# A two-layer encoder on one core: tiles moved to other start addresses within a partition of SBUF

## The chip, the cores and the metric

The kernel runs on 1 core of one Trainium2 chip. The metric is the device time of one execution in microseconds (us). All inputs, weights and outputs are float32. TensorE (PE) multiplies, VectorE (DVE), ScalarE (ACT) and GpSimd (POOL) do the rest, SyncE (SP) issues most of the loads.

## The reference, cut to what matters

```python
for l in range(2):                      # x: (1, 512, 1024)
    x = x + 0.5 * swiglu(rmsnorm(x, ffn1_norm[l]), ffn1_wg[l], ffn1_wu[l], ffn1_wd[l])
    h = rmsnorm(x, mix_norm[l])
    x = x + (even_mixer(h, ...) if l % 2 == 0 else odd_mixer(h, ...))
    x = x + 0.5 * swiglu(rmsnorm(x, ffn2_norm[l]), ffn2_wg[l], ffn2_wu[l], ffn2_wd[l])
return rmsnorm(x, final_norm)

def swiglu(x, wg, wu, wd):              # wg, wu: (1024, 2816), wd: (2816, 1024)
    return (jax.nn.silu(x @ wg) * (x @ wu)) @ wd
```

The even mixer is differential attention beside a 2-D neighbourhood attention; the odd one an RG-LRU beside a latent attention. Both have one input and one output projection. Nothing of this is changed.

## The kernel before, in words

Activations lie channel by token: 8 tiles of 128 channels by 512 tokens. Weights stream in as units of 128 x 2048 values (1 MB) into two slots of `raw`, loaded by SP. Each float32 operand of a product is split into a high part (ACT copies it to the type float32r) and a low part (DVE subtracts), and each product is three matmuls, hi by hi, hi by lo and lo by hi, in the helper `three` (L357 to L361). Its second argument is the stationary operand (the weights, 128 x 128, loaded into TensorE by LDWEIGHTS), its fourth the moving one. In the profile's names `ps<-tmh,wh` reads: into PSUM, moving tile `tmh`, stationary tile `wh`. The order of the work on each engine is written out by hand, with semaphores between the engines.

There are four feed-forward blocks (`ffn_pe`, L909, with f = 0 to 3). Each has three stages on TensorE:

- **Up**: three pairs of gate and up units in the plain way (`ffn_up_pe`, L467). The moving tiles are `xgh[:, k, :]` and `xgl[:, k, :]`, 512 columns each, so 288 matmuls a block.
- **Products**: the other eight pairs (RP = 8, NS = 3) by a Strassen-Winograd scheme. `prods_pe` (L551) runs the 14 steps of `STEPS` (L60), each of 4 x 3 = 12 matmuls with 256 moving columns: 168 in one iteration, 8 iterations a block, 32 in all. The moving tiles are picked by `right` (L503). Eight of the steps use `tmh`/`tml` (four tiles S1 to S4 of 4 x 256 columns), six use B11, B21 and B22, which are 256 of the 512 columns of rows of `xgh`/`xgl`. They are written by `sums_hi`, `sums_lo`, `right_hi` and `right_lo` (L689 to L708). Beside them ACT and DVE prepare the stationary tiles into slots of `wh` and `wl` (L570, L581) and combine the results (L605, L626).
- **Down**: 11 units, `down_pe` (L734) and `down_last_pe` (L748), each 48 matmuls with 512 moving columns. Even units read `ash`/`asl`, odd ones the first of the four tiles of `tmh`/`tml`, as 2 x 2 x 256 columns (`a_part`, L712; written at L726 and L732). The last unit of the last block is done in halves of 256 tokens (`final_pe`, L792).

**Where the tiles lie.** `sb` (L71) takes memory from one stack in a partition of SBUF, each start rounded up to 32 bytes; a closed stack gives its memory to the next. 1,152 bytes lie ahead of the first tile (1,024 of scratch for DMAs and 128 of constants), so `x` begins at byte 1152, which is 128 modulo 256. `xgh`, `xgl`, `raw`, `wh`, `wl`, `rB`, `sqt`, `acc`, `ones` and `ident` follow in sizes that are whole multiples of 256 bytes: all at 128. `gain`, `cvec` and `small` (224, 192 and 544 bytes) put what follows, the tiles of the feed-forward blocks (`a32`, `tmh`, `tml`, `tg`, `sg`, `mc`, `ash`, `asl`, `ws`) and the whole even mixer, at 64 modulo 256. In the odd mixer all up to `knl` is at 64 and what follows `xcp_end` (`qrh` to `krl`, `cqh`, `cql`, `dTh`, `dTl`) at 128. A stationary tile is 512 bytes of a partition and starts at a multiple of 512 from the start of `wh` or `wl`.

Of the kernel before, what the change touches and what calls it, by code (L numbers as in the profile page):

```python
# [24 lines left out]
F32 = mybir.dt.float32  # L25
F32R = mybir.dt.float32r

P = 128
SEQ, D, FF = 512, 1024, 2816
# [23 lines left out]
HALF = SEQ // 2  # L53
# [4 lines left out]
B11, B21, B22 = range(4, 7)  # L58
# [6 lines left out]
def build_trunk(nc, xT, units, gains, consts, colvec, lamvec, rpb, ident_d, perm_d, rope_a, rope_d, masks_d, last_gain, out):  # L65
    ctx = ExitStack()
    with ctx:
# [3 lines left out]
        def sb(name, shape, dt=F32, stack=ctx):  # L71
            return stack.enter_context(nc.sbuf_tensor(name, shape, dt))


        x = sb("x", [P, KD, SEQ])
        xg_mem = ExitStack()
        xgh = sb("xgh", [P, KD, SEQ], F32R, xg_mem)
        xgl = sb("xgl", [P, KD, SEQ], F32R, xg_mem)
# [13 lines left out]
        small = sb("small", [P, 136])  # L92


        ffn_mem = ExitStack()
        a32 = sb("a32", [P, NF, SEQ], F32, ffn_mem)
        tmh = sb("tmh", [P, 4, 4, HALF], F32R, ffn_mem)
        tml = sb("tml", [P, 4, 4, HALF], F32R, ffn_mem)
        tg = sb("tg", [P, 2, SEQ], F32, ffn_mem)
        sg = sb("sg", [P, 2, SEQ], F32, ffn_mem)  # L100
        mc = sb("mc", [P, 2, 3, HALF], F32, ffn_mem)
        sum_mem = ExitStack()
# [4 lines left out]
        xn = a32[:, 14:22, :]  # L107
# [38 lines left out]
        pN = sb("pN", [P, 2, 5 * P], F32, even_mem)  # L146
        bTh = sb("bTh", [P, 2, 3, 2 * P], F32R, even_mem)
# [3 lines left out]
        qb32 = sb("qb32", [P, 2, SEQ], F32, even_mem)  # L151
        mxl = sb("mxl", [P, 4, SEQ], F32R, even_mem)
# [19 lines left out]
        sb("xcp_end", [P, 12], F32, odd_mem)  # L172
# [330 lines left out]
        def right(b, k):  # L503

            if b < B11:
                return tmh[:, b, k, :], tml[:, b, k, :]
            rows, cols = {B11: (k, slice(0, HALF)), B21: (4 + k, slice(0, HALF)), B22: (4 + k, slice(HALF, SEQ))}[b]
            return xgh[:, rows, cols], xgl[:, rows, cols]
# [175 lines left out]
        def right_part(i):  # L684

            rows, cols = ((slice(0, 4), slice(0, HALF)), (slice(4, 8), slice(0, HALF)), (slice(4, 8), slice(HALF, SEQ)))[i]
            return xgh[:, rows, cols], xgl[:, rows, cols], xn[:, rows, cols]
# [24 lines left out]
        def a_part(i, k2):  # L712

            return (ash[:, k2, :], asl[:, k2, :]) if i % 2 == 0 else (tmh[:, 0, 2 * k2:2 * k2 + 2, :], tml[:, 0, 2 * k2:2 * k2 + 2, :])

        def a_tile(i, k2, j=0):
            a = a32[:, bass.ds(2 * i + 4 * j + k2, 1), :]
            return a if i % 2 == 0 else a.rearrange("p o (a b) -> p (o a) b", a=2)
# [2028 lines left out]
```

## Time and profile before

| | before |
|---|---|
| median of 3 runs | 1916.97 us (1916.32 to 1918.15) |
| the profiled execution, first to last instruction | 1912.0 us |
| PE matmul busy | 1878.0 us (98%), 11410 matmuls |
| LDWEIGHTS busy | 1640.7 us (86%) |
| DVE / ACT / POOL busy | 1305.9 / 920.3 / 222.7 us |
| DMA | 177.72 MB, mean 93 GB/s |

The profiled execution has no other time than its span. The span runs from the first to the last instruction of the core; the runs' times hold some start and end around it, 4.97 us by the two figures. In rows of instruction groups the columns are line, engine, operation, what it writes from what, the shape, its count, then busy time and the mean ns of one, then the idle time before it and what ended it. A matmul's own duration (some 280 or 395 ns) is a latency; since matmuls are pipelined, what one costs in a row of them is the distance between two starts.

### The profile page before, as it was taken

To read this page: it belongs to the slowest core of one execution; us is meant where nothing else is said; L and a number is where in the kernel's file an instruction comes from. 1 tells how busy PE (TensorE), PEld (TensorE's weight loads), DVE (VectorE), ACT (ScalarE), POOL (GpSimd) and SP (SyncE) were. 2 spreads that over 40 slices of the span, in tenths; PEclk is the share of its full clock that TensorE was granted. 3 is DMA by queue.
4 is the path that set the end of the run, shared out by engine and by line. 5 is a ranking of instruction groups with operands and counts; after the bars stand their busy time and mean duration, and the time that the engine had idled before them with its cause. 6 is when DMAs were issued, how large, how long until landed. Compare 5 with 4: busy or idle time off the path is not lost.

```text
span 1912.0 us, 31629 instructions
## 1 busy us (share of the span) xinstructions
PE 1878.0 (98%) x11410; PEld 1640.7 (86%) x11410; DVE 1305.9 (68%) x1921; ACT 920.3 (48%) x1589; POOL 222.7 (12%) x205
## 2 busy tenths in 40 slices
PE   8999999999999999999999999999999999999998
PEld 6899988778888889997888999888776788999887
DVE  7899843567656679983357989435796677999434
ACT  5455532427556445552243555333487543555323
POOL 0100000210233210000021000001146221000001
PEclk9999999999999999999999999999999999999999
DMA  5233332222211323333222232322321022333331
GB/s 179 69 109 110 112 107 99 92 89 55 91 45 47 104 71 111 102 117 111 88 88 89 89 121 98 132 88 88 103 86 45 23 69 86 111 110 108 112 105 60
DMA packets 36718, 177.72 MB, mean 93 GB/s; under 512 B 12560, under 2 KB 14096, under 8 KB 16160
## 3 DMA queue, kind: packets, MB, share of 16 engines
q1 hardware_dynamic: 34496, 173.24, 26.8%
q10 hardware_dynamic: 1952, 2.85, 0.5%
q8 instruction: 50, 0.82, 0.2%
q0 software_dynamic: 192, 0.59, 0.1%
q14 instruction: 28, 0.23, 0.0%
HBM read 174.56 MB, written 2.10 MB: 92 GB/s over the span
## 4 chain that ended last, share of the span: by engine, by line
PE 90%; DVE 4%; ACT 3%; issue 1%; DMA 1%; POOL 0%; ACTq 0%; POOLq 0%; DVEq 0%
PE ps L359 29%; PE ps L361 28%; PE ps L360 28%; PE ps L1690 1%; DVE wl L287 1%; ACT wh L283 1%; PE ps L1713 1%; PE ps L1222 1%; PE ps L1294 1%; DMA raw<-in_units 1%; DVE u L2503 0%; PE ps L1421 0%; PE ps L1284 0%; PE ps L1204 0%; DVE xgl L412 0%
## 5 line engine op out<-in xcount | busy, mean ns | idle before, releaser
L359 PE MATMUL ps<-xgh,wh 128*128 128x256 f32 (+1 forms) x1472 | 495.7, 337 | 9.7 <-DVE xgl L708 3.9
L361 PE MATMUL ps<-xgh,wl 128*128 128x256 f32 (+1 forms) x1472 | 490.9, 334 | 0.0
L360 PE MATMUL ps<-xgl,wh 128*128 128x256 f32 (+1 forms) x1472 | 489.9, 333 | 0.0
L287 DVE TENSOR_TENSOR wl<-raw,wh 128x2048 fp32r<-128x2048 f32 (+1 forms) x92 | 212.7, 2312 | 351.6 <-ACT wh L283 351.4
L359 PE MATMUL ps<-tmh,wh 128*128 128x256 f32 (+1 forms) x1344 | 411.0, 306 | 0.0
L360 PE MATMUL ps<-tml,wh 128*128 128x256 f32 (+1 forms) x1344 | 410.1, 305 | 0.0
L361 PE MATMUL ps<-tmh,wl 128*128 128x256 f32 (+1 forms) x1344 | 409.6, 305 | 0.0
L283 ACT ACTIVATE wh<-raw 128x2048 fp32r<-128x2048 f32 (+1 forms) x92 | 174.6, 1898 | 358.1 <-PE ps L361 356.9
L359 PEld LDWEIGHTS ps<-xgh,wh 128*128 128x128 f32 x1472 | 278.0, 189 | 42.6 <-issue 5.3
L360 PEld LDWEIGHTS ps<-xgl,wh 128*128 128x128 f32 x1472 | 278.1, 189 | 29.5 <-issue 2.2
L361 PEld LDWEIGHTS ps<-xgh,wl 128*128 128x128 f32 x1472 | 278.1, 189 | 27.8
L359 PEld LDWEIGHTS ps<-tmh,wh 128*128 128x128 f32 x1344 | 252.9, 188 | 14.6
L360 PEld LDWEIGHTS ps<-tml,wh 128*128 128x128 f32 x1344 | 252.9, 188 | 14.5
L361 PEld LDWEIGHTS ps<-tmh,wl 128*128 128x128 f32 x1344 | 252.6, 188 | 14.5
L581 DVE TENSOR_TENSOR wl<-ws,wh 128x512 fp32r<-128x512 f32 x256 | 175.1, 685 | 22.5 <-ACT wh L570 22.5
L570 ACT ACTIVATE wh<-ws 128x512 fp32r<-128x512 f32 x256 | 156.8, 624 | 33.6 <-PE ps L361 17.3
L605 ACT ACTIVATE mc<-ps 128x256 f32<-128x256 f32 x192 | 73.2, 381 | 189.5 <-PE ps L361 189.5
L446 POOL TENSOR_TENSOR acc<-acc,sqt 128x512 f32<-128x512 f32 x35 | 52.4, 1497 | 929.4 <-ACT sqt L435 925.5
L359 PE MATMUL ps<-ash,wh 128*128 128x512 f32 (+1 forms) x400 | 155.5, 389 | 1.8 <-DVE wl L287 1.8
L361 PE MATMUL ps<-ash,wl 128*128 128x512 f32 (+1 forms) x400 | 154.5, 386 | 0.0
L360 PE MATMUL ps<-asl,wh 128*128 128x512 f32 (+1 forms) x400 | 154.5, 386 | 0.0
L581 DVE TENSOR_TENSOR wl<-raw,wh 128x512 fp32r<-128x512 f32 x192 | 131.2, 685 | 0.0
(318 smaller groups left out, 2654.1 us busy)
## 6 DMA issues: line engine op xcount, KB each, us to landing
raw<-in_units SPq DMA_DIRECT2D x160, 1024.0 KB, 5.0
out<-xg SPq DMA_DIRECT2D x4, 512.0 KB, 2.6
relb<-in_rpb SPq DMA_DIRECT2D x64, 24.0 KB, 2.2
x<-in_xT ACTq DMA_DIRECT2D x2, 512.0 KB, 6.9
x<-in_xT SPq DMA_DIRECT2D x2, 512.0 KB, 7.6
raw<-in_units SPq DMA_DIRECT2D x2, 256.0 KB, 5.6
raw<-in_units ACTq DMA_DIRECT2D x2, 256.0 KB, 9.5
xg<-in_last_gain ACTq DMA_DIRECT2D x1, 512.0 KB, 3.7
```

The source lines that it names most:

```text
L283: nc.scalar.activation(wh[:, c % 2, 0:n], raw[:, c % 2, 0:n], ACT.Copy).then_inc(w_hi, 1)
L287: nc.vector.tensor_tensor(wl[:, c % 2, 0:n], raw[:, c % 2, 0:n], wh[:, c % 2, 0:n].bitcast(F32), ALU.subtract).then_inc(w_lo, 1)
L359: nc.tensor.matmul(dst, lh, rh, start=first, stop=False, skip_group_check=onto)
L360: nc.tensor.matmul(dst, lh, rl, start=False, stop=False, skip_group_check=onto)
L361: return nc.tensor.matmul(dst, ll, rh, start=False, stop=last, skip_group_check=onto)
L446: nc.gpsimd.tensor_tensor(acc[:, :], acc[:, :], sqt[:, b % 2, :], ALU.add).then_inc(sq_sum, 1)
L570: ins = nc.scalar.activation(slot(wh, B, j), operand(B, j), ACT.Copy)
L581: ins = nc.vector.tensor_tensor(slot(wl, B, j), operand(B, j), slot(wh, B, j).bitcast(F32), ALU.subtract)
L605: nc.scalar.activation(mc[:, x_, (A11, S2, S1).index(a), :], ps[:, 4 * x_, 0:HALF], ACT.Copy).then_inc(s_copy, 1)
L1222: mm = nc.tensor.matmul(ps[:, b + m, :], qb[r, a, t * P:(t + 1) * P], kb[r, a, :], start=s == 0, stop=s == 2)
L1294: mm = nc.tensor.matmul(ps[:, 6 + u % 2, 0:P], aT_of(aT, u)[:, k, :], va[:, k, a * P:(a + 1) * P], start=k == 0, stop=k == TT - 1)
L1690: mm = nc.tensor.matmul(ps[:, mla_bank(i) + t, :], q[:, t * P:(t + 1) * P], k, start=half == 0 and s == 0, stop=half == 1 and s == 2)
```

## The change

It inserts tiles that nobody uses (`base`, `phase`, `tm_phase`, `ash_phase`, `bT_phase`, `mxl_phase`, a longer `xcp_end`) so that others start elsewhere, lays `tmh` and `tml` out with 64 elements to spare, reads the odd down units' operand at an offset of 16 elements in them (`tah`, `tal`), and packs B11, B21 and B22 one behind the other in `xgh` and `xgl` from element 16 on, where they were halves of rows. No instruction is added or taken away. By the same arithmetic as above the starts modulo 256 are:

| tile | as | before | after |
|---|---|---|---|
| `wh`, `wl`, `xgh`, `xgl`, `raw`, `ident` | weights, 512-column moving, transposes | 128 | 0 |
| `ash`, `asl`, and the odd down units' tile (`tmh`, then `tah`) | 512-column moving | 64 | 0 |
| `tmh`, `tml` in products | 256-column moving | 64 | 192 |
| B11, B21, B22 in `xgh`, `xgl` | 256-column moving | 128 | 64 |
| `mxh`, `mxl`, `knh`, `knl`, `uh`, `ul` | 512-column moving | 64 | 0 |
| `bTh`, `bTl` (moving) with `vbh`, `vbl` (weights) | 256-column moving | 64 with 64 | 192 with 0 |
| `dTh`, `dTl` (moving) with `xgh`, `xgl` (weights) | 256-column moving | 128 with 128 | 224 with 0 |

```diff
@@ -72,6 +72,7 @@
             return stack.enter_context(nc.sbuf_tensor(name, shape, dt))
 
 
+        sb("base", [P, 32])
         x = sb("x", [P, KD, SEQ])
         xg_mem = ExitStack()
         xgh = sb("xgh", [P, KD, SEQ], F32R, xg_mem)
@@ -90,15 +91,21 @@
         gain = sb("gain", [P, 7 * KD])
         cvec = sb("cvec", [P, 48])
         small = sb("small", [P, 136])
+        sb("phase", [P, 16])
 
 
         ffn_mem = ExitStack()
         a32 = sb("a32", [P, NF, SEQ], F32, ffn_mem)
-        tmh = sb("tmh", [P, 4, 4, HALF], F32R, ffn_mem)
-        tml = sb("tml", [P, 4, 4, HALF], F32R, ffn_mem)
+        sb("tm_phase", [P, 48], F32, ffn_mem)
+        tmh_mem = sb("tmh", [P, 4 * 4 * HALF + 64], F32R, ffn_mem)
+        tml_mem = sb("tml", [P, 4 * 4 * HALF + 64], F32R, ffn_mem)
+        tmh, tml = (m[:, 0:16 * HALF].rearrange("p (t k n) -> p t k n", t=4, k=4) for m in (tmh_mem, tml_mem))
+
+        tah, tal = (m[:, 16:16 + 2 * SEQ].rearrange("p (k n) -> p k n", k=2) for m in (tmh_mem, tml_mem))
         tg = sb("tg", [P, 2, SEQ], F32, ffn_mem)
         sg = sb("sg", [P, 2, SEQ], F32, ffn_mem)
         mc = sb("mc", [P, 2, 3, HALF], F32, ffn_mem)
+        sb("ash_phase", [P, 16], F32, ffn_mem)
         sum_mem = ExitStack()
         ws = sb("ws", [P, 4, SEQ], F32, sum_mem)
         sum_mem.close()
@@ -144,11 +151,13 @@
 
 
         pN = sb("pN", [P, 2, 5 * P], F32, even_mem)
+        sb("bT_phase", [P, 48], F32, even_mem)
         bTh = sb("bTh", [P, 2, 3, 2 * P], F32R, even_mem)
         bTl = sb("bTl", [P, 2, 3, 2 * P], F32R, even_mem)
 
         bm = sb("bm", [P, 2, 8, 8, WIN], F32, even_mem)
         qb32 = sb("qb32", [P, 2, SEQ], F32, even_mem)
+        sb("mxl_phase", [P, 16], F32, even_mem)
         mxl = sb("mxl", [P, 4, SEQ], F32R, even_mem)
 
         sB = sqt[:, :, :].rearrange("p s (h k) -> p s h k", h=2)
@@ -169,7 +178,7 @@
         rg_mem.close()
         knh = sb("knh", [P, 4, SEQ], F32R, odd_mem)
         knl = sb("knl", [P, 4, SEQ], F32R, odd_mem)
-        sb("xcp_end", [P, 12], F32, odd_mem)
+        sb("xcp_end", [P, 52], F32, odd_mem)
         qrh = sb("qrh", [P, 2, SEQ], F32R, odd_mem)
         qrl = sb("qrl", [P, 2, SEQ], F32R, odd_mem)
         krh = sb("krh", [P, 2, SEQ], F32R, odd_mem)
@@ -504,8 +513,13 @@
 
             if b < B11:
                 return tmh[:, b, k, :], tml[:, b, k, :]
-            rows, cols = {B11: (k, slice(0, HALF)), B21: (4 + k, slice(0, HALF)), B22: (4 + k, slice(HALF, SEQ))}[b]
-            return xgh[:, rows, cols], xgl[:, rows, cols]
+            i = (B11, B21, B22).index(b)
+            return right_tiles(xgh, i)[:, k, :], right_tiles(xgl, i)[:, k, :]
+
+        def right_tiles(buf, i):
+
+            o = 16 + (0, 8, 4)[i] * HALF
+            return buf[:, :, :].rearrange("p k s -> p (k s)")[:, o:o + 4 * HALF].rearrange("p (k n) -> p k n", k=4)
 
         def left_count(f, r, j):
 
@@ -684,7 +698,7 @@
         def right_part(i):
 
             rows, cols = ((slice(0, 4), slice(0, HALF)), (slice(4, 8), slice(0, HALF)), (slice(4, 8), slice(HALF, SEQ)))[i]
-            return xgh[:, rows, cols], xgl[:, rows, cols], xn[:, rows, cols]
+            return right_tiles(xgh, i), right_tiles(xgl, i), xn[:, rows, cols]
 
         def sums_hi(act, f, t):
             act.wait_ge(s_sum, (4 + 8 * RP) * f + (1, 3, 3, 4)[t])
@@ -711,11 +725,10 @@
 
         def a_part(i, k2):
 
-            return (ash[:, k2, :], asl[:, k2, :]) if i % 2 == 0 else (tmh[:, 0, 2 * k2:2 * k2 + 2, :], tml[:, 0, 2 * k2:2 * k2 + 2, :])
+            return (ash[:, k2, :], asl[:, k2, :]) if i % 2 == 0 else (tah[:, k2, :], tal[:, k2, :])
 
         def a_tile(i, k2, j=0):
-            a = a32[:, bass.ds(2 * i + 4 * j + k2, 1), :]
-            return a if i % 2 == 0 else a.rearrange("p o (a b) -> p (o a) b", a=2)
+            return a32[:, bass.ds(2 * i + 4 * j + k2, 1), :]
 
         def a_hi_act(act, f, i, j=0):
```

## Rows read from the trace of the kernel before

**Rows 1.** The page: span, busy time, granted clock, chain that ended last.
```profile
span 1912.0 us, 31629 instructions
...
PE 1878.0 (98%) x11410; PEld 1640.7 (86%) x11410; DVE 1305.9 (68%) x1921; ACT 920.3 (48%) x1589; POOL 222.7 (12%) x205
...
PEclk9999999999999999999999999999999999999999
...
PE 90%; DVE 4%; ACT 3%; issue 1%; DMA 1%; POOL 0%; ACTq 0%; POOLq 0%; DVEq 0%
```

**Rows 2.** Instruction groups of PE by shape, L359 alone (one of three).
```profile
L359 PE MATMUL ps<-tmh,wh 128*128 128x256 f32 x1024 | 284.4, 278 | 0.0
...
L359 PE MATMUL ps<-xgh,wh 128*128 128x512 f32 x704 | 278.9, 396 | 5.8 <-DVE xgl L412 2.9 <-DVE tg L980 1.5 <-DVE wl L287 1.3
...
L359 PE MATMUL ps<-xgh,wh 128*128 128x256 f32 x768 | 216.9, 282 | 3.9 <-DVE xgl L708 3.9
...
L359 PE MATMUL ps<-ash,wh 128*128 128x512 f32 x368 | 146.0, 397 | 1.8 <-DVE wl L287 1.8
...
L359 PE MATMUL ps<-tmh,wh 128*128 128x512 f32 x320 | 126.6, 396 | 0.0
...
L359 PE MATMUL ps<-dTh,xgh 128*128 128x256 f32 x64 | 19.6, 306 | 1.0 <-ACT rB L1749 1.0
...
L359 PE MATMUL ps<-mxh,wh 128*128 128x512 f32 x32 | 14.6, 455 | 1.2 <-DVE x L1509 1.2
...
L359 PE MATMUL ps<-ash,wh 128*128 128x256 f32 x32 | 9.5, 297 | 0.0
```

**Rows 3.** Timeline of PE in the up stage (start us, duration us); 18 starts apart.
```profile
650.91 0.39 PE L359 MATMUL ps<-xgh,wh 128*128 128x512 f32 x1
...
654.99 0.39 PE L359 MATMUL ps<-xgh,wh 128*128 128x512 f32 x1
```

**Rows 4.** Timeline of PE in the down stage; 24 starts apart.
```profile
261.97 0.40 PE L359 MATMUL ps<-ash,wh 128*128 128x512 f32 x1
...
267.57 0.40 PE L359 MATMUL ps<-ash,wh 128*128 128x512 f32 x1
```

**Rows 5.** Timeline of PE in products: 12 starts apart, then 30 starts.
```profile
101.18 0.28 PE L359 MATMUL ps<-xgh,wh 128*128 128x256 f32 x1
...
102.62 0.28 PE L359 MATMUL ps<-xgh,wh 128*128 128x256 f32 x1
...
103.67 0.28 PE L359 MATMUL ps<-tmh,wh 128*128 128x256 f32 x1
...
107.08 0.28 PE L359 MATMUL ps<-xgh,wh 128*128 128x256 f32 x1
```

**Rows 6.** Engines in one iteration of the products (us, busy us, count, clock, DMA share).
```profile
107.08:126.59 19.51, 19.51 (x170) 19.51 (x169) 17.55 (x33) 10.96 (x22) 0.00 (x0) 1.00 0.33 109
```

**Rows 7.** Timeline of the weight load in products.
```profile
105.38 0.19 PEld L360 LDWEIGHTS ps<-tml,wh 128*128 128x128 f32 x1
105.49 0.19 PEld L361 LDWEIGHTS ps<-tmh,wl 128*128 128x128 f32 x1
```

**Rows 8.** Timeline of PE in the neighbourhood attention; 6 starts apart.
```profile
573.42 0.28 PE L359 MATMUL ps<-bTh,vbh 128*128 128x256 f32 x1
...
574.13 0.22 PE L359 MATMUL ps<-bTh,vbh 128*128 128x128 f32 x1
```

**Rows 9.** Timeline of PE in the last unit of the last block; 15 starts apart.
```profile
1890.13 0.28 PE L359 MATMUL ps<-ash,wh 128*128 128x256 f32 x1
...
1891.90 0.28 PE L359 MATMUL ps<-ash,wh 128*128 128x256 f32 x1
```

**Rows 10.** Instruction groups by shape: DVE's subtraction from `ws` and from `raw`.
```profile
L581 DVE TENSOR_TENSOR wl<-ws,wh 128x512 fp32r<-128x512 f32 x256 | 175.1, 685 | 22.5 <-ACT wh L570 22.5
L581 DVE TENSOR_TENSOR wl<-raw,wh 128x512 fp32r<-128x512 f32 x192 | 131.2, 685 | 0.0
```

**Rows 11.** DMA issues: KB each, median us to landing.
```profile
raw<-in_units SPq DMA_DIRECT2D x160, 1024.0 KB, 5.0
```

## The prediction

> **What bounds the kernel now.** The page comes first [rows 1]. PE is busy for 1878.0 of 1912.0 us, its granted clock is full in all 40 slices (the level of 2.4 GHz), and 90% of the chain that ended last is PE's. Every other engine has room over the whole span. So the time is the number of matmuls times the distance between their starts, and the change alters no count: it can only alter distances. I therefore read the timeline of PE and divide. Up, with 512 columns of `xgh` (starts at 128 modulo 256, weights at 128): (654.99 - 650.91) / 18 = 226.7 ns [rows 3]. Down, with 512 columns of `ash` or `tmh` (at 64, weights at 128): (267.57 - 261.97) / 24 = 233.3 ns [rows 4]. Products, with 256 columns of `xgh` (at 128): (102.62 - 101.18) / 12 = 120.0 ns; of `tmh` (at 64): (107.08 - 103.67) / 30 = 113.7 ns [rows 5]. At 2.4 GHz, 512 columns take 213.3 ns and 256 take 106.7, so each matmul has 7 to 20 ns more than its columns.
>
> Shapes are equal, PE waits for nobody in these stretches, and in products the two kinds alternate every few microseconds under the same load of DVE and ACT. What differs is where the moving tile starts. The sign is odd: 64 is worse for 512 columns and better for 256. The next weight load is under way while a matmul runs: in products loads begin 0.11 us apart like the matmuls and last 0.19 us [rows 7]. So two streams read SBUF at once, and I take what counts to be the **distance** between their starts: moving less weights is 0 for `xgh` and -64 (that is 192) for `tmh` and `ash`. One row tests distance against place: in the neighbourhood attention both operands are at 64, distance 0, and six starts take (574.13 - 573.42) / 6 = 118.3 ns [rows 8], which is like `xgh` in a short run and not like `tmh`, though the place is `tmh`'s. That is a shift of both by 64 without effect. The change shifts the weights by 128.
>
> **The change part by part.**
>
> (a) Down, 512 columns, from distance 192 to 0. Count: 3 x (368 + 320) = 2064 matmuls [rows 2]. I take the 226.7 ns of the other 512-column matmuls at distance 0 [rows 3]: 2064 x (233.3 - 226.7) = **-13.6 us**. They stand on the path; DVE and ACT have little to do there. Bounds: nothing (place counts otherwise) to the bare 213.3 ns, -41 us.
>
> (b) The 512-column moving tiles of the mixers at 64 go the same way. 3 x 32 for `mxh` [rows 2] give 96 x 6.6 ns = -0.6 us; the smaller groups of the odd layer are of that size and partly behind waits, so **-0.6 us** in all.
>
> (c) Products. One iteration takes 19.51 us [rows 6] and has 168 matmuls; 6 of 14 steps read `xgh`. Its 72 matmuls are at distance 0 now; the count in the trace agrees, 3 x 768 = 2304 = 32 x 72, and 3 x 1024 = 32 x 96 for `tmh` [rows 2]. Afterwards `tmh` is at 192 with weights at 0: the same distance as now. B11, B21 and B22 are at 64 with weights at 0: distance +64, which no row of the trace has. Bounds for it: 113.7 ns (the pattern repeats every 128 bytes, so +64 is like -64) and 120.0 ns (it is no better than now). I take 113.7: nearest in kind, since with two streams that step by equal lines half a period either way is the same meeting. Then 168 x 113.7 = 19.10 us, and 32 x (19.51 - 19.10) = **-13.1 us**. With no gain for `xgh`, 0.
>
> (d) Is there cover for a faster PE? DVE is busy 17.55 us of the 19.51 [rows 6], more than any other; at 19.10 us it has 1.5 us left, and an iteration can't go under some 17.6 us. In the down stage there is no such neighbour. Loads land 5.0 us after issue [rows 11], two in 19 us, and DMA is a third busy [rows 6]: later loads don't become the end. What is late next is DVE, but only some 1.5 us an iteration further on.
>
> (e) DVE, ACT and the DMAs meet other addresses too. `ws` at 64 and `raw` at 128 cost DVE the same 685 ns [rows 10], so nothing. The writes of B11 to B22 become contiguous; as many elements, same count, nothing either.
>
> (f) `dTh` and `bTh` as moving tiles go from distance 0 to 224 and 192. 3 x 64 matmuls of `dTh` [rows 2] by at most 6.3 ns either way are 1.2 us, among waits; I count 0.
>
> Sum: -13.6 - 0.6 - 13.1 = -27.3 us, from the profiled 1912.0 to 1884.7 us. The median of the runs lies 4.97 us above that span, so I forecast **1890 us**.
>
> **A rule against it.** The row says that a matmul with the same shape costs 233.3 or 226.7 ns by its tile [rows 3, 4]. The Trainium skill, TensorE: Matmul & The Clock Gate, section Step-by-step, says that TensorE has two independent read ports and that loading the next weights takes no bandwidth from the running matmul. By that rule distances could not matter and the sum would be 0. The trace speaks against it as far as two tiles can.
>
> **The rivals.**
>
> *No change (5%).* The differences belong not to the address but to the tile: order of operands, row pitch (2048 bytes between tiles of `xgh`, 1024 of `tmh`), what PE did before. For it: pitch and address change together between `xgh` and `tmh`, and the last unit shows that distance isn't all: 256 columns of `ash`, distance 192, take (1891.90 - 1890.13) / 15 = 118.0 ns [rows 9] where `tmh` at 192 takes 113.7. Against it: [rows 8]. Time 1917.
>
> *Only the 512-column part works (17%).* Distance +64 isn't -64, and `xgh` keeps its 120.0 ns in products. Only (a) and (b) are left: 1917 - 14 = 1903.
>
> *The 256-column matmuls fall into the slower rhythm (9%).* Two streams can lock into more than one rhythm, as [rows 9] against [rows 5] suggests, and after the change the products are entered from another one. At 118.0 ns an iteration takes 19.82 us: 32 x 0.31 = +9.9 us; with (a) and (b) -4.3 us: 1913.
>
> *Place counts as well, for the better (13%).* Weights at 0 touch two blocks of 256 bytes instead of three, a 512-column tile 8 instead of 9. The price has one bound, the bare columns: 512-column ones at 213.3 ns give 2112 x 13.4 + 2064 x 20 + 96 x 20 = 71.5 us (2112 = 3 x 704 [rows 2]), products at DVE's 17.6 us an iteration 32 x 1.9 = 61 us. Half of the lesser part beyond my sum, some 30 us, is as far as I would go: 1860. The same page, section Back-to-back issue gap, gives N / 2.4 + 2.5 ns for warm matmuls, an estimate of 215.8 and 109.2 ns; by it the gain would end near 2112 x 10.9 + 2160 x 17.5 + 32 x 1160 = 98 us. Nothing here comes near those distances.
>
> *Place counts, for the worse (6%).* Both streams of the up stage then begin at 0 modulo 256, together at one edge, and every 512-column matmul goes to the worse distance. Price: `xgh` 2112 x 6.6 = +13.9 us, (a) and (b) gain nothing, and all 5376 of the products take 120.0 ns, 20.16 us an iteration, 32 x 0.65 = +20.8 us. Together +35: 1952. It decides against the change once the 512-column mean of 4272 matmuls is above the present (2112 x 226.7 + 2160 x 233.3) / 4272 = 230.0 ns with products no faster.
>
> **How the numbers follow.** The forecast has 50%, the others 5, 17, 9, 13 and 6. The range has to hold 8 in 10: forecast, half gain and slow rhythm are 76%, and a part of the deeper gain comes in down to 1866. What is left out is no change, slower, and the deepest gains. So 1866 to 1913. A measurement of this kernel can tell about 0.2% (3.8 us) from no change. Faster by more than that: forecast, half gain, deeper gain and most of the slow rhythm, 0.87; within it 0.06 (no change and a little of the slow rhythm); slower 0.07.
>
> **What would show it.** In the changed kernel's timeline: down-stage starts 226.7 ns apart instead of 233.3 (a); product steps on `xgh` and on `tmh` alike near 113.7 and an iteration of 19.1 us (c), with no PE wait on L581 (d); up still 226.7. Up at another distance than 226.7 would refute that only the distance between the streams counts. If `tmh` in products leaves 113.7, the rhythm rival or place is at work; if DVE's 685 ns changes, (e) is wrong.

## The result and the profile after

| | before | after |
|---|---|---|
| median of the runs | 1917.56 us (1916.32 to 1918.47, 4 runs) | 1904.22 us (1900.70 to 1906.12, 4 runs) |
| ratio | | 0.9931, interval 0.9919 to 0.9942 |
| the profiled execution: span | 1912.0 us | 1904.1 us |

The change is worth 13.3 us, where 27 were forecast. The page of the changed kernel, the lines that answer to [rows 1]:

```profile
span 1904.1 us, 31629 instructions
...
PE 1871.1 (98%) x11410; PEld 1646.9 (86%) x11410; DVE 1307.5 (69%) x1921; ACT 921.0 (48%) x1589; POOL 222.9 (12%) x205
...
PEclk9999999999999999999999999999999999999999
...
PE 91%; DVE 4%; ACT 2%; issue 1%; DMA 1%; POOL 0%; ACTq 0%; POOLq 0%; DVEq 0%
```

PE is as much the bound as before: 98% busy, 91% of the chain that ended last. The counts are the same, so again only distances between starts can have moved. Lines have moved down in the file: the three matmuls of `three` are L368 to L370 now (L359 to L361 before), DVE's subtraction is L595 (before L581).

The timeline of PE (start us, duration us) in the places of [rows 3 to 5]: two product steps on `tmh` and two on `xgh` in block 0; the down stage; the up stage; two steps on `xgh` and two on `tmh` in block 1. Lines that follow each other in a group are 24, 24, 48, 18, 24 and 24 starts apart.

```profile
123.10 0.28 PE L368 MATMUL ps<-tmh,wh 128*128 128x256 f32 x1
...
125.82 0.28 PE L368 MATMUL ps<-xgh,wh 128*128 128x256 f32 x1
...
128.65 0.28 PE L368 MATMUL ps<-tmh,wh 128*128 128x256 f32 x1
...
246.87 0.39 PE L368 MATMUL ps<-tmh,wh 128*128 128x512 f32 x1
...
257.75 0.39 PE L368 MATMUL ps<-ash,wh 128*128 128x512 f32 x1
...
650.82 0.39 PE L368 MATMUL ps<-xgh,wh 128*128 128x512 f32 x1
...
654.90 0.39 PE L368 MATMUL ps<-xgh,wh 128*128 128x512 f32 x1
...
749.73 0.28 PE L368 MATMUL ps<-xgh,wh 128*128 128x256 f32 x1
...
752.56 0.28 PE L368 MATMUL ps<-tmh,wh 128*128 128x256 f32 x1
...
755.38 0.28 PE L368 MATMUL ps<-xgh,wh 128*128 128x256 f32 x1
```

- Down: (257.75 - 246.87) / 48 = 226.7 ns, from 233.3 [rows 4]. Up: (654.90 - 650.82) / 18 = 226.7 ns, as before [rows 3].
- Products in block 0: `tmh` (125.82 - 123.10) / 24 = 113.3 ns, `xgh` (128.65 - 125.82) / 24 = 117.9 ns.
- Products in block 1, at the very same addresses: `xgh` (752.56 - 749.73) / 24 = 117.9 ns, `tmh` (755.38 - 752.56) / 24 = 117.5 ns.

The view of one stretch (busy us of PE, weight loads, DVE, ACT, POOL, each with its count; granted clock; DMA share; GB/s), for one iteration of the products in block 0 and in block 1, and between them two neighbouring stretches of the even mixer:

```profile
118.91:138.29 19.38, 19.38 (x170) 19.38 (x169) 17.65 (x33) 10.98 (x22) 0.00 (x0) 1.00 0.32 109
...
549.60:556.20 6.60, 4.72 (x39) 4.36 (x38) 4.92 (x16) 5.16 (x13) 3.61 (x6) 1.00 0.00 0
...
556.20:563.00 6.80, 6.80 (x25) 5.70 (x24) 2.26 (x8) 3.47 (x10) 3.12 (x4) 0.50 0.00 0
...
742.66:762.45 19.79, 19.79 (x171) 19.79 (x169) 17.74 (x33) 10.97 (x22) 0.00 (x0) 1.00 0.31 106
```

An iteration takes 19.38 us in block 0 and 19.79 in block 1, against 19.51 before [rows 6]. DVE is busy for 17.65 to 17.74 us of it, and PE, busy throughout, waits for nobody there. I added up every stage of the two profiled executions: products from their first start to the down stage's first, down from its first start to its last, the mixer from there to the next products:

| stage | before, blocks 0 to 3 | after | difference |
|---|---|---|---|
| down | 3 x 123.1, 126.4 us | 3 x 119.6, 123.3 us | -13.6 us |
| products | 158.2, 158.2, 158.2, 158.1 us | 157.2, 160.1, 157.3, 160.1 us | +2.0 us |
| even mixer with the up stages beside it | 342.8 us | 346.4 us | +3.6 us |
| all else | 441.0 us | 441.0 us | 0.0 us |

The sum is -8.0 us; the two spans differ by 7.9. "All else" is 0.0 only in sum. In the odd mixer the granted clock of the profiled execution after is 0.50 from 1378.8 to 1382.2 us, and that piece takes 1.4 us more (18.17 against 16.76 us), while before its clock was full; the way to the first products is 0.5 us shorter, and small differences elsewhere make up the rest. The +3.6 us is no work of the change: the row of 556.20 to 563.00 us shows a granted clock of 0.50, the 1.2 GHz level, for 6.8 us just after a stretch in which PE was busy for only 4.72 of 6.60 us. At half the clock 6.8 us cost some 3.4 us (an estimate). In the profiled execution of before the same place kept its clock:

```profile
552.00:559.00 7.00, 5.16 (x39) 4.36 (x37) 4.89 (x14) 4.78 (x12) 3.25 (x6) 1.00 0.00 0
```

Without the 3.6 and the 1.4 us of the two half-clock stretches the spans would differ by some 12.9 us, near the 13.3 of the medians.

Other runs of before did not keep it: of the 31 made beside the experiments the two shortest (1913.42 and 1914.05 us) have a mean granted clock of 0.999, the five longest (1919.83 to 1920.51 us) have 0.995, and the others lie between in both. The profiled execution of before had none in the mixers (its mean granted clock is 0.999), and that is most of the "4.97 us" between its span and the median: a run's time is 1.8 us above its own span (1905.9 against 1904.1 here), and the rest goes with the clock. (Where in a run a stretch lies is shown for the profiled executions alone.) The medians carry such stretches on both sides, so I go by their difference of 13.3 us.

DVE's subtraction from `ws` and `raw`, as in [rows 10]:

```profile
L595 DVE TENSOR_TENSOR wl<-ws,wh 128x512 fp32r<-128x512 f32 x256 | 175.2, 686 | 22.6 <-ACT wh L584 22.6
...
L595 DVE TENSOR_TENSOR wl<-raw,wh 128x512 fp32r<-128x512 f32 x192 | 131.2, 685 | 0.0
```

### The profile page after: what moved, and what is told of

Read it like the earlier page. It is cut to its first block, busy times and chain, and to the rows that moved or that the text cites. A ratio compares the mean times of both kernels' runs of the same rounds, so it can differ in the third digit from the quotient of the medians.

```text
span 1904.1 us, 31629 instructions
## 1 busy us (share of the span) xinstructions
PE 1871.1 (98%) x11410; PEld 1646.9 (86%) x11410; DVE 1307.5 (69%) x1921; ACT 921.0 (48%) x1589; POOL 222.9 (12%) x205
## 4 chain that ended last, share of the span: by engine, by line
PE 91%; DVE 4%; ACT 2%; issue 1%; DMA 1%; POOL 0%; ACTq 0%; POOLq 0%; DVEq 0%
PE ps L368 29%; PE ps L369 28%; PE ps L370 28%; PE ps L1703 1%; DVE wl L296 1%; ACT wh L292 1%; PE ps L1726 1%; PE ps L1235 1%; PE ps L1307 1%; DMA raw<-in_units 1%; DVE u L2516 0%; PE ps L1434 0%; PE ps L1297 0%; PE ps L1217 0%; DVE xgl L421 0%
## 5 line engine op out<-in xcount | busy, mean ns | idle before, releaser
L368 PE MATMUL ps<-xgh,wh 128*128 128x256 f32 (+1 forms) x1472 | 494.0, 336 | 8.9 <-DVE xgl L722 4.0
L370 PE MATMUL ps<-xgh,wl 128*128 128x256 f32 (+1 forms) x1472 | 488.7, 332 | 0.0
L368 PE MATMUL ps<-tmh,wh 128*128 128x256 f32 (+1 forms) x1344 | 409.8, 305 | 0.0
L370 PE MATMUL ps<-tmh,wl 128*128 128x256 f32 (+1 forms) x1344 | 409.8, 305 | 0.0
L368 PEld LDWEIGHTS ps<-xgh,wh 128*128 128x128 f32 x1472 | 276.4, 188 | 42.0 <-issue 6.5
L370 PEld LDWEIGHTS ps<-xgh,wl 128*128 128x128 f32 x1472 | 276.2, 188 | 27.8
L370 PEld LDWEIGHTS ps<-tmh,wl 128*128 128x128 f32 x1344 | 254.2, 189 | 12.4
L368 PEld LDWEIGHTS ps<-tmh,wh 128*128 128x128 f32 x1344 | 252.4, 188 | 12.5
L595 DVE TENSOR_TENSOR wl<-ws,wh 128x512 fp32r<-128x512 f32 x256 | 175.2, 686 | 22.6 <-ACT wh L584 22.6
L584 ACT ACTIVATE wh<-ws 128x512 fp32r<-128x512 f32 x256 | 157.0, 625 | 34.4 <-PE ps L370 18.1
L619 ACT ACTIVATE mc<-ps 128x256 f32<-128x256 f32 x192 | 73.4, 382 | 191.3 <-PE ps L370 191.3
L368 PE MATMUL ps<-ash,wh 128*128 128x512 f32 (+1 forms) x400 | 153.1, 383 | 1.7 <-DVE wl L296 1.7
L370 PE MATMUL ps<-ash,wl 128*128 128x512 f32 (+1 forms) x400 | 152.2, 381 | 0.0
L595 DVE TENSOR_TENSOR wl<-raw,wh 128x512 fp32r<-128x512 f32 x192 | 131.2, 685 | 0.0
```

Source lines behind the costliest of these rows:

```text
L368: nc.tensor.matmul(dst, lh, rh, start=first, stop=False, skip_group_check=onto)
L370: return nc.tensor.matmul(dst, ll, rh, start=False, stop=last, skip_group_check=onto)
L584: ins = nc.scalar.activation(slot(wh, B, j), operand(B, j), ACT.Copy)
L595: ins = nc.vector.tensor_tensor(slot(wl, B, j), operand(B, j), slot(wh, B, j).bitcast(F32), ALU.subtract)
L619: nc.scalar.activation(mc[:, x_, (A11, S2, S1).index(a), :], ps[:, 4 * x_, 0:HALF], ACT.Copy).then_inc(s_copy, 1)
```

## The experiments

The open question after the result is the products: why `xgh` went only from 120.0 ns (119.1 in the first of two steps, behind `tmh`) to 117.9 ns, and why `tmh`, whose distance was not altered, has two values. My theory: the spacing depends on the distance between the moving and the stationary tile, modulo 256 bytes, and on a rhythm into which the two streams lock on entry. Rivals: the place itself counts; the load of the other engines counts; the order or the pitch of the operands counts.

**A map of distances.** `map1` is a kernel of PE alone (it computes nothing of the reference). It runs groups of 48 matmuls in the pattern of `three`, 512 columns and 256 columns in turn, over four starts of the weights and eight of the moving tile. Behind them come, for the weights at 0 and at 128, 48 matmuls with tiles 2048 bytes apart and 48 in the order of the last unit.

```python
for w in range(4):          # weights at 0, 64, 128, 192 modulo 256
    for m in range(8):      # moving tile at 0, 32, ... 224
        up(w, m)            # 48 matmuls, 512 columns
        prod(w, m)          # 48 matmuls, 256 columns
...
```

> A kernel that computes nothing of the reference: its output is a bank of PSUM. TensorE runs the kernel's three matmuls over tiles at chosen starts, DVE, ACT and the loads at rest: for weights at 0, 64, 128, 192 modulo 256 and moving tiles at 0, 32 ... 224, first 48 matmuls of 512 columns as in the up stage, then 48 of 256 columns as in products; then, for weights at 0 and 128, 48 with the row pitch that B11 to B22 had before, and 48 in the order of the last unit. Theory (distance): the starts' spacing depends on moving less weights alone, so rows for weights at 0, 64, 128, 192 are one row turned round; 512 columns 226.7 ns at distance 0 and 233.3 at 192; 256 columns 120 ns at 0, 113.6 at 192, 117.8 at 64. Rival (place): the rows differ in more than a turn, and weights at 0 show other numbers than weights at 128 at equal distance. Rival (load): with DVE and ACT at rest the excess over 213.3 and 106.7 ns goes away.

Timeline of PE in `map1`, two starts within a group of 256 columns, 33 starts apart: weights and moving tile both at 0; weights 0 and moving 64; weights 64 and moving 0; weights 128 and moving 64.

```profile
42.89 0.28 PE L42 MATMUL ps<-X,W 128*128 128x256 f32 x1
...
46.85 0.28 PE L42 MATMUL ps<-X,W 128*128 128x256 f32 x1
...
76.36 0.28 PE L42 MATMUL ps<-X,W 128*128 128x256 f32 x1
...
80.10 0.28 PE L42 MATMUL ps<-X,W 128*128 128x256 f32 x1
...
177.35 0.28 PE L42 MATMUL ps<-X,W 128*128 128x256 f32 x1
...
181.09 0.28 PE L42 MATMUL ps<-X,W 128*128 128x256 f32 x1
...
345.39 0.28 PE L42 MATMUL ps<-X,W 128*128 128x256 f32 x1
...
349.27 0.28 PE L42 MATMUL ps<-X,W 128*128 128x256 f32 x1
```

They give 120.0, 113.3, 113.3 and 117.6 ns. The third and the fourth have the same distance, 192. All groups from their 13th start to their last, by distance (ns between starts, lowest to highest over the four starts of the weights, in the last row over two):

| moving less weights, mod 256 | 0 | 32 | 64 | 96 | 128 | 160 | 192 | 224 |
|---|---|---|---|---|---|---|---|---|
| 512 columns | 226.6-226.7, first group 229.5 | 233.3-233.4 | 228.8 | 233.4 | 232.4-233.5 | 234.3 | 233.3-233.4 | 233.4 |
| 256 columns | 120.0 | 116.7 | 113.3-113.4 | 119.9 | 118.7-119.9 | 117.3-118.7 | 113.3-117.8 | 118.3 |
| 256 columns, rows 2048 bytes apart | 120.0 | 117.7-117.8 | 117.7-117.8 | 120.1 | 118.7 | 117.3-117.4 | 113.3 | 118.3 |

This follows: for 512 columns the rows for the four starts of the weights are one row, turned round, but for the very first group and one at 128 (232.4 ns). For 256 columns so are three of the four. The fourth, the weights at 128, differs at three distances: 119.9, 117.3 and 117.8 ns at 128, 160 and 192, where the others have 118.7, 118.7 and 113.4. These are the groups with which that row began; in the last line of the table the same weights have 113.3 at 192, so it isn't their place. The order of the last unit gives that last line again within 0.1 ns. Distance counts, place doesn't, and with DVE and ACT idle the numbers are those of the kernel, so their load doesn't count either. Both ways in which "place counts" fall. But for 256 columns the distances 32, 64, 128, 160 and 192 have two values, which the address doesn't explain: the last row has 117.8 ns at 64, where the one above has 113.3.

**The same kernel, finer.** `map2` puts the weights at 0 and moves the other tile by 16 bytes; six more groups have high and low part at different distances. It computes nothing of the reference either.

> As map1 (nothing of the reference is computed, the output is a bank of PSUM; TensorE alone is at work), weights at 0 modulo 256, moving tiles at 0, 16, 32 ... 240, and six cases with the high and the low moving tile at different starts (192 and 64, 64 and 192, 0 and 192, 192 and 0, 0 and 64, 64 and 0). Theory: a smooth function of distance would put values for 16, 48, 80 ... between their neighbours of map1; for 256 columns 64 and 192 stay the lowest at 113.4 ns, for 512 columns 0 stays at 226.7 ns. Rival (the unit is 32 or 64 bytes): 16 reads like 0, 48 like 32, and so on. Rival (a better place exists): some distance is under 113 or under 226 ns.

| distance | 0 | 16 | 32 | 48 | 64 | 80 | 96 | 112 | 128 | 144 | 160 | 176 | 192 | 208 | 224 | 240 |
|---|---|---|---|---|---|---|---|---|---|---|---|---|---|---|---|---|
| 512 columns | 226.7 | 231.6 | 233.3 | 233.3 | 228.8 | 231.1 | 233.4 | 230.9 | 232.4 | 233.3 | 234.3 | 233.3 | 233.3 | 234.7 | 233.3 | 236.6 |
| 256 columns | 120.0 | 116.6 | 116.7 | 118.3 | 113.3 | 118.4 | 120.0 | 113.3 | 118.7 | 118.7 | 117.3 | 119.3 | 113.3 | 119.1 | 118.3 | 117.1 |

16 bytes already count (231.6 against 226.7 ns), so the rival with a unit of 32 or 64 bytes falls. Nothing lies under 226.7 and 113.3 ns; the mixed groups took 228.9 to 234.7 and 117.7 to 118.9 ns. So 0 is the best distance for 512 columns and the worst for 256, and 64, 112 and 192 can be the best for 256.

**The way in.** `entry` (PE, with a wait before each trial; it computes nothing of the reference) runs a group at one distance and then a group of 256 columns at another, eight trials of each pair.

```python
for t in range(8):
    start()                 # wait: 0.66 to 0.88 us between two starts
    prod(0, 0)              # distance 0
    mm = prod(0, 12)        # distance 192
```

> Nothing of the reference is computed; the output is a bank of PSUM. Weights at 0, six kinds of way into the products' 48 matmuls, eight trials each, every trial after a wait of TensorE for a DVE operation of 8 lengths: 48 at distance 64 then 48 at 192; 192 then 192; 0 then 192; 0 then 64; 512 columns at 0 then 64; 512 columns at 0 then 192. Theory (two rhythms): at 64 and at 192 a series runs at 113.4 or at 117.8 ns from its first dozen matmuls to its end, and the way in chooses; behind distance 0 at 256 columns all eight trials take 113.4 at 192, as in the kernel before; behind a wait both rhythms occur. Rival (other engines make the slow rhythm): with DVE and ACT idle all series at 64 and 192 take 113.4 ns. Rival (slow only after a switch from 64 to 192 or back): the 192 then 192 trials are all quick.

Timeline of PE in `entry`, 33 starts apart in each pair: 256 columns at distance 0 and then at 192; 512 columns at distance 0 and then 256 at 192.

```profile
232.03 0.28 PE L45 MATMUL ps<-X,W 128*128 128x256 f32 x1
...
235.99 0.28 PE L45 MATMUL ps<-X,W 128*128 128x256 f32 x1
...
237.72 0.28 PE L42 MATMUL ps<-X,W 128*128 128x256 f32 x1
...
241.47 0.28 PE L42 MATMUL ps<-X,W 128*128 128x256 f32 x1
...
563.87 0.39 PE L45 MATMUL ps<-X,W 128*128 128x512 f32 x1
...
571.35 0.39 PE L45 MATMUL ps<-X,W 128*128 128x512 f32 x1
...
573.44 0.28 PE L42 MATMUL ps<-X,W 128*128 128x256 f32 x1
...
577.33 0.28 PE L42 MATMUL ps<-X,W 128*128 128x256 f32 x1
```

That is 120.0, then 113.6 (113.3 by the starts before rounding); and 226.7, then 117.9. All trials:

| first group | second group | second at 113.3 | at 117.8 |
|---|---|---|---|
| 256 columns at 0 (120.0 ns) | 192 | 8 | 0 |
| 256 columns at 0 | 64 | 0 | 8 |
| 512 columns at 0 (226.7 ns) | 192 | 0 | 8 |
| 512 columns at 0 | 64 | 0 | 8 |
| 256 columns at 64 (117.8 in 7 of 8) | 192 | 2 | 6 |
| 256 columns at 192 (113.3 in 6 of 8) | 192 | 6 | 2, those that began so |

This settles it. At distances 64 and 192 there are two rhythms, 113.3 and 117.8 ns. Which one holds is chosen on entry and kept while the distance stays; after a wait it varies from trial to trial. From distance 0 the way led into the quick one at 192 in all eight trials, and at 64 in none. In the kernel before, the six steps on `xgh` stood at distance 0: slow themselves at 120.0 ns, they put every following `tmh` step into the quick rhythm. The change took this away. The trace of before shows the reset itself: in the first iteration of blocks 0 to 2 step 8, a `tmh` step that starts late (129 to 140 ns after the last), takes 117.8 or 117.9 ns, step 9 passes distance 0, and the `tmh` step 10 has 113.4 or 113.5 again. [rows 9] is of the same kind: the last unit comes out of 512-column matmuls and has 118.0 ns at distance 192. Which way in made it slow isn't shown: it comes from 512 columns at 192, from where `map1` led to 113.4 ns in three groups and to 117.8 in one.

**The parts alone.** `down_only` is the kernel before with `ash` and the odd units' operand put at 128, the weights' own start (distance 0); `a_part` and `a_tile` are as in the change, and the products stay.

```diff
-        tmh = sb("tmh", [P, 4, 4, HALF], F32R, ffn_mem)
+        tmh_mem = sb("tmh", [P, 4 * 4 * HALF + 64], F32R, ffn_mem)
...
+        tah, tal = (m[:, 16:16 + 2 * SEQ].rearrange("p (k n) -> p k n", k=2) for m in (tmh_mem, tml_mem))
...
+        sb("ash_phase", [P, 16], F32, ffn_mem)
```

> The kernel before with the operand of the down stage alone moved to 128 (ash and asl by 64 bytes, the odd units' tile by 16 elements within tmh and tml), the same distance 0 as up. Theory: down 226.7 instead of 233.3 ns, 2064 x 6.6 = 13.6 us less, products as before at 19.52 us an iteration in all four blocks: 1904 us. Rival (rhythm): the way into the next block changes, and some blocks' products go to 19.8 us: 2 us more for each. Rival (the clock): if the mixers lose some 4 us as in the changed kernel, the time is 1908.

It took 1905.13 us (1904.43 to 1905.82) against 1917.90, ratio 0.9935 [0.9919, 0.9952]: as much as the whole change brought in its first set of runs. Its down stages are 3.5 us shorter each, and an iteration of the products is as before:

```profile
118.57:138.09 19.52, 19.52 (x170) 19.52 (x169) 17.66 (x33) 10.96 (x23) 0.00 (x0) 1.00 0.30 108
```

`products_only` is the counterpart, the changed kernel with the down operands back at distance 192.

```diff
-        tah, tal = (m[:, 16:16 + 2 * SEQ].rearrange("p (k n) -> p k n", k=2) for m in (tmh_mem, tml_mem))
+        tah, tal = (m[:, 0:2 * SEQ].rearrange("p (k n) -> p k n", k=2) for m in (tmh_mem, tml_mem))
...
-        sb("ash_phase", [P, 16], F32, ffn_mem)
```

> The changed kernel with the down stage's operands at distance 192 as before (ash, asl and the odd units' tile at 192 modulo 256, weights at 0). Theory: down 233.3 ns again, so 13.6 us more than the changed kernel, 1918; the products' part of the change is worth -1 to +2 us a block and near nothing in sum, the time that of the kernel before within 4 us. Rival (something else of the shift brings part of the gain): clearly under 1914.

1920.38 us (1916.86 to 1925.81, 10 runs) against 1918.32: ratio 1.0016 [1.0004, 1.0028]. In its profile all four blocks are slow, 160.1 us of products each:

```profile
119.59:139.37 19.78, 19.78 (x170) 19.78 (x169) 17.75 (x33) 10.96 (x22) 0.00 (x0) 1.00 0.31 106
```

The span, 1919.5 us, is 7.5 above that of before, and 4 x (160.1 - 158.2) = 7.6. The medians differ by only 2.1 us (interval 0.8 to 5.4), so other executions probably had quick stretches; they have no trace. The products' part of the change gains nothing and costs a little.

**The common shift alone.** `no_shift` is the changed kernel without `base`: every tile is 128 bytes lower, distances are the same.

```diff
-        sb("base", [P, 32])
```

> The changed kernel without the tile base alone: everything 128 bytes earlier, weights at 128, 512-column tiles at 128, tmh at 64, B11 to B22 at 192; all distances are those of the changed kernel. Theory (distance): 226.7 ns down and up, 117.8 ns on xgh and 113.6 or 117.6 on tmh, so 1904 us as changed, within 4. Rival (place counts): another spacing in some of them, and another time; the shift was part of the gain or of the loss.

1907.15 us (1902.80 to 1910.06), ratio 0.9951 [0.9932, 0.9970], and the changed kernel's two rhythms in block 0 and block 1:

```profile
119.44:138.83 19.39, 19.39 (x171) 19.39 (x169) 17.65 (x33) 10.97 (x22) 0.00 (x0) 1.00 0.32 109
...
739.62:759.41 19.79, 19.79 (x170) 19.79 (x169) 17.73 (x33) 10.97 (x22) 0.00 (x0) 1.00 0.30 106
```

Place modulo 256 has no part in it, in the kernel as in the bench. The even mixer was 342.8 us here, without a half-clock stretch in it.

**The changed kernel again.** The same kernel in another set of runs, on one chip with `products_only` and `changed_silu`.

> The changed kernel itself once more, on the chip of the two kernels beside it. Expected: 1904 us within 4; two of the four blocks' products in the quick rhythm on tmh (157.2 us) and two in the slow one (160.1 us), as in both looks so far, if the way in decides; other blocks if small differences in time decide.

1910.74 us (1907.91 to 1912.60, 6 runs), ratio 0.9962 [0.9949, 0.9974]: 7 us over what was expected. All four blocks were slow in its profile, from their second iteration on:

```profile
119.33:139.11 19.78, 19.78 (x170) 19.78 (x169) 17.75 (x33) 10.95 (x22) 0.00 (x0) 1.00 0.32 106
```

One slow block costs 160.1 - 157.2 = 2.9 us. With none quick the steps give -13.6 - 0.6 + 7.6 = -6.6 us, and the medians differ by 7.6. So this kernel's time moves with a draw of lots, in which before had a certain outcome: all eight blocks in the profiles of before and `down_only` take 158.1 or 158.2 us.

The trace shows when the lot is drawn. PE waits twice in the first iteration of a block: before step 1 (1.28 us between two starts, for DVE's `xgl`) and, where the `tmh` steps 2 to 4 were quick, before step 8 (for a copy of ACT's, see below). Block 0 of `changed_again`, 21 starts apart within the `tmh` steps 3 and 4, the two starts around the second wait, and 21 apart within steps 10 and 11:

```profile
83.98 0.28 PE L368 MATMUL ps<-tmh,wh 128*128 128x256 f32 x1
...
86.36 0.28 PE L368 MATMUL ps<-tmh,wh 128*128 128x256 f32 x1
...
90.78 0.28 PE L370 MATMUL ps<-tmh,wl 128*128 128x256 f32 x1
90.98 0.36 PE L368 MATMUL ps<-tmh,wh 128*128 128x256 f32 x1
...
93.89 0.28 PE L368 MATMUL ps<-tmh,wh 128*128 128x256 f32 x1
...
96.36 0.28 PE L368 MATMUL ps<-tmh,wh 128*128 128x256 f32 x1
```

That is 113.3 ns ahead of the wait of 0.20 us and 117.6 behind it, at one distance. Blocks 2 and 3 here and blocks 1 to 3 of `products_only` did the same. Block 0 of the changed kernel met the wait too (0.22 us) and kept the quick rhythm. Once the quick rhythm was lost without such a wait, for one step (step 8 in the fifth iteration of its block 2); why isn't shown.

**All products at distance 192.** `right192` puts B11, B21 and B22 there instead of 64.

```diff
-            o = 16 + (0, 8, 4)[i] * HALF
+            o = 48 + (0, 8, 4)[i] * HALF
```

> The changed kernel with B11, B21 and B22 at element 48 instead of 16, so at 192 modulo 256 where tmh is, weights at 0. Theory: their steps go from 117.8 to 113.6 ns and an iteration of the products from 19.39 to 19.1 us, 32 x 0.3 = 9 us less where tmh is in its quick rhythm: 1895 us or less. Rival (row pitch or tile, not distance): they stay at 117.8 ns and the time at 1904. Rival (rhythm): all 256-column steps take 117.6 ns in some blocks whatever the place, so 1895 plus 3 us for each such block.

1907.11 us (1903.53 to 1909.73), ratio 0.9940 [0.9919, 0.9960]: no better than the changed kernel, where 1895 or less was expected. Blocks 0 and 1 were slow throughout. Block 2 was quick for seven steps, until a wait of 0.36 us before step 8. Block 3 was quick up to the wait before step 8 of its seventh iteration, and slow from there on:

```profile
119.45:139.23 19.78, 19.78 (x170) 19.78 (x169) 17.74 (x33) 10.97 (x22) 0.00 (x0) 1.00 0.31 106
...
1659.81:1679.05 19.24, 19.24 (x170) 19.12 (x169) 17.54 (x33) 10.97 (x22) 0.00 (x0) 1.00 0.32 109
```

This shows the rhythm held over 168 matmuls and more when no wait and no step at distance 0 comes between, for good or ill. Block 3 shows also what is late next: its quick spacing alone gives 168 x 113.3 = 19.03 us, and 0.2 are missing. The timeline of ACT and PE there:

```profile
1669.30 0.63 ACT L625 ACTIVATE sg<-tg 128x512 f32<-128x512 f32 x1 [1.59 <-DVE tg L640]
...
1669.83 0.61 ACT L584 ACTIVATE wh<-ws 128x512 fp32r<-128x512 f32 x1
...
1670.36 0.36 ACT L619 ACTIVATE mc<-ps 128x256 f32<-128x256 f32 x1
...
1670.57 0.28 PE L370 MATMUL ps<-tmh,wl 128*128 128x256 f32 x1
...
1670.77 0.39 PE L368 MATMUL ps<-tmh,wh 128*128 128x256 f32 x1
...
1670.99 0.28 PE L369 MATMUL ps<-tml,wh 128*128 128x256 f32 x1
```

PE's starts are 0.11 us apart elsewhere; those at 1670.77 and 1670.99 come 0.20 and 0.22 us after the ones before them. The first matmul of step 8 needs the bank that ACT's copy (L619) empties, and this copy ends at 1670.72, behind the silu (L625) and a split (L584) in ACT's queue.

**A distance 0 put back.** `b21_at_0` has B11 and B22 at 192 and B21 at 0, so that steps on B21 pay 119 to 120 ns and set the rhythm for all others.

```diff
-            o = 16 + (0, 8, 4)[i] * HALF
+            o = (48, 8 * HALF + 64, 48 + 4 * HALF)[i]
```

> The changed kernel with B11 and B22 at 192 modulo 256 and B21 at 0, so that each iteration passes distance 0 twice (steps 1 and 9) before tiles at 192. Theory (two rhythms, and distance 0 leads into the quick one): steps on B21 take 120 ns, all others 113.4, in every block; an iteration 144 x 113.4 + 24 x 120 = 19.2 us plus some 0.1 us of waits, 158.2 to some 155.5 us a block: 6 to 10 us under down_only (1905), so 1895 to 1899. Rival (the slow rhythm belongs to the tile in xgh or to the load of the other engines): B11 and B22 stay near 118 ns, an iteration of 19.5 to 19.8 us, 1905 to 1910.

1897.43 us (1895.20 to 1897.49), ratio 0.9891 [0.9874, 0.9907]. Every block is in the quick rhythm; the gap before step 8 is back in blocks 1 to 3. Where it turned a step 8 slow (117.8 ns in the fourth iteration of block 1), B21 in step 9 set it right:

```profile
118.65:137.85 19.20, 19.20 (x170) 19.20 (x169) 17.63 (x33) 10.97 (x22) 0.00 (x0) 1.00 0.33 110
...
736.91:756.25 19.34, 19.34 (x170) 19.29 (x169) 17.58 (x33) 10.97 (x22) 0.00 (x0) 1.00 0.31 108
```

`b21_at_0_silu` also moves the silu one step later in ACT's order, behind the copy that PE waits for.

```diff
-                if j == 5:
+                if j == 6:
```

> b21_at_0 with ACT's first silu of an iteration moved behind its copy of step 6. In right192's block in the quick rhythm TensorE waited 0.2 us an iteration before step 8 for that copy, which stood behind the silu. Theory: with the quick rhythm in all blocks the wait goes and 32 x 0.1 to 0.2 = 3 to 6 us come off b21_at_0: 1891 to 1895. Rival: ACT has another wait in its place (the combine that silu feeds), and the time is that of b21_at_0.

1892.04 us (1890.06 to 1894.71), ratio 0.9859 [0.9842, 0.9875]: faster than both kernels, and 19.20 us an iteration in all four blocks:

```profile
118.36:137.56 19.20, 19.20 (x171) 19.20 (x170) 17.57 (x33) 10.97 (x22) 0.00 (x0) 1.00 0.33 110
...
741.15:760.35 19.20, 19.20 (x170) 19.20 (x169) 17.58 (x33) 10.97 (x22) 0.00 (x0) 1.00 0.32 109
```

**The silu alone.** `changed_silu` is the changed kernel with only that second edit, to see what belongs to it.

> The changed kernel with ACT's first silu of an iteration moved behind its copy of step 6, the other half of b21_at_0_silu alone. Theory: in the changed kernel TensorE is never quick enough to meet that wait (iterations of 19.39 and 19.79 us without a gap), so nothing: 1904 us within 3. Rival (the moved silu is worth its 5 us by itself): 1899.

1902.17 us (1897.30 to 1909.85, 6 runs), ratio 0.9925 [0.9904, 0.9947]. Its profile has 157.0, 157.0, 160.1 and 157.0 us of products: three blocks quick. Quick iterations take 19.39 us and slow ones 19.79, as without the edit. But the changed kernel beside it, on the same chip, took 1910.74 us, 8.6 more, and the traces show a cause: with the silu moved, PE no longer waits before step 8. Without this edit seven blocks were quick when they met that wait in their first iteration (in the profiles of the changed kernel, `changed_again` and `products_only`), and six of them lost the rhythm there; here three entered quick and all three kept it. How much of the 8.6 us this is, one profile of each kernel doesn't tell.

## Why the forecast's size was wrong

The sign was right, and the time lies inside the range; the gain is half of what I forecast.

- **(a) is exact.** 2064 matmuls from 233.3 to 226.7 ns were to give -13.6 us; the down stages are 3 x 3.5 + 3.1 = 13.6 us shorter, and `down_only` has the whole gain of the change.
- **(b) is of the right size, not in its place.** `mxh` stayed at 233 ns or above; `knh` and `knl` went from 233 to 227 (96 matmuls, 0.6 us). Against that stand `cqh` and `cql`, which the change moves from distance 0 to 224 and the prediction doesn't name: 48 matmuls went from 227 to 235 ns in the median, some 0.3 us. Why `mxh` didn't move wasn't followed up.
- **(c) is the term that failed**, forecast at -13.1 us and measured at +2.0. The step is "half a period either way is the same meeting": I took 113.7 ns for distance +64 from a `tmh` row at 192. `map1` shows that 64 does reach 113.3 ns, so the bound was not false; but it has a second rhythm at 117.8 ns, and in the kernel it was in that one in every step but one (step 1 of block 2). +64 and -64 are not the same meeting where they follow each other: in the five profiles that have both in products (the changed kernel, `no_shift`, `changed_again`, `products_only`, `changed_silu`), none of 1260 passages from one to the other has the quick spacing on both sides, and none of eight in `entry`. What I left out altogether is that a step's spacing depends on the step ahead of it. Half of the `tmh` blocks lost their 113.3 ns though nothing about them was altered, because the steps at distance 0 that had set their rhythm were gone and the waits chose instead: 32 x (168 x 113.7 ns) became 19.39 us in two blocks and 19.79 in two.
- **(d)** named DVE as late next, with 1.5 us to spare. DVE didn't come up; ACT's copy behind the silu did, at 113.3 ns, for 0.2 us an iteration. Busy sums don't show such a wait, the order in one queue does.
- **(e)** stands: DVE's 685 ns became 686 and 685, loads land after 4.9 us. **(f)** stands: `dTh` went from 120 to 119 ns in the median.
- **The offset** of 4.97 us was not all start and end of a run. 1.8 us of it is; the rest goes with this execution of before having no half-clock stretch in its mixers, as its mean clock of 0.999 beside the runs' 0.995 to 0.999 suggests. By 1.8 us alone the sum would have been 1886.5 us, further off; against the median it was right to add it all.
- **The rivals.** By time, "only the 512-column part works" (1903) came true, though its reason only in part: from distance 0 the way led to 113.3 ns at 192 and to 117.8 at 64, but 64 by itself isn't worse than 192, and `xgh` didn't keep its 120.0 ns. The mechanism was that of "the slower rhythm": 118.0 ns and 19.82 us were its numbers, 117.6 to 117.9 ns and 19.79 us the trace's, in half of the blocks here and in all of `changed_again` (1910.7, where the rival had 1913). I gave it 9% while [rows 9] showed both rhythms at one distance; that row deserved an explanation before a sum was built over it. [rows 8], which I set against place, couldn't decide: the same matmuls, moved to distance 192, went only from 118 to 117 ns in the median. It is `map1` and `no_shift` that show it. "No change" and both forms of "place counts" fell with `map1` and `no_shift`.
- The Trainium skill, TensorE: Matmul & The Clock Gate, section Step-by-step: what each phase is for, has two independent read ports for the moving operand and the weights. The runs contradict what would follow, that distances can't matter: with all else equal the spacing moves between 113.3 and 120.0 ns, and between 226.7 and 236.6, by the distance of the two tiles, and between 113.3 and 117.8 ns by the way in.

## What to carry to other kernels

Where PE is the bound and each matmul loads its weights, look at the distance between the two tiles modulo 256 bytes: 0 for 512 float32r columns; for 256 columns 192, with a group at distance 0 ahead of it and again behind each wait. A wait of 0.2 us cost more than itself here: the rhythm behind it was lost in six of seven blocks, at 0.4 us in every iteration that followed. A spacing read from a trace belongs to its predecessor as well as to its addresses: before a term is carried over, look whether any row shows the same addresses with another value, and ask what set it. And run a change of this kind several times: a mean over a draw of lots moves by more (1904.2 and 1910.7 us for the same kernel) than one set of runs suggests.

## What was not expected of the hardware

- Two steady rhythms at one distance, 113.3 and 117.8 ns for 256 columns, the slow one held over whole blocks of 1344 matmuls (some 160 us). A wait of 0.2 us can end the quick one, and at 64 and 192 in turn the two are never quick together.
- The dependence isn't monotone: distances 0, 16, 32, 48, 64 give 120.0, 116.6, 116.7, 118.3 and 113.3 ns for 256 columns, and 226.7, 231.6, 233.3, 233.3 and 228.8 for 512.
- The same even mixer falls to the 1.2 GHz level for 6.8 us in one execution (the changed kernel's, `changed_again`'s) and not at all in another (before's, `no_shift`'s): 346.4 and 342.8 us for that segment, after much the same work. PE was busy 4.72 of 6.60 us ahead of the fall, and 5.16 of 7.00 us in the same place where none came.
